# Squared sums tile by tile and a store in four parts, in a two-layer decoder trunk

## The chip, the cores and the metric

The kernel runs on one core of a Trainium2 chip. The metric is the device time of one execution in microseconds: before the change 3164.01 us, median of two runs (3163.38 to 3164.64).

## The reference

The program computes two layers of a decoder trunk on X of 512 tokens by 1024 channels, with a memory of 256 tokens. Each layer has three residual steps, and each step begins with an RMS norm over the channels:

```
rmsnorm(x, g) = x * rsqrt(mean(x * x, axis=-1) + 1e-6) * g
x = x + merged(rmsnorm(x)) @ w_out                       # three branches, merged by gates
x = x + cross_attention(rmsnorm(x), rmsnorm(mem)) @ wo
x = x + swiglu(rmsnorm(x))                               # layer 0; top-2-of-8 experts in layer 1
return rmsnorm(x, final_norm_g)
```

So there are nine norms: one of the input X; in each layer one of the memory, one of X ahead of the cross attention and one of X ahead of the FFN; one of X between the layers; and the final one. A norm needs the sum of squares over all 1024 channels before it can scale any of them.

## The kernel before

X is held transposed: eight tiles of 128 channels (partitions) by 512 tokens. A sum over channels is a product with a matrix of ones on TensorE, which adds up over the eight tiles in one PSUM bank. `norm` on ScalarE (line 1025) loads the table set that holds Ln and Exp, squares tile after tile into two buffers, tA and tE in turn, and hands each to `sumsq` on TensorE (line 615); a buffer is squared into again once its product is done. Then `rsqrt` (line 1015) makes rinv by Ln and Exp. VectorE's `norm` (line 1316) multiplies X by the gain and rinv, ScalarE rounds that to its high part h_hi, VectorE subtracts to get the low part h_lo. Line 1614 does the same for the router in layer 1, and line 1822 makes the output tiles.

The products that follow are done in three passes, high by low, low by high and high by high (`prod3`, lines 485 to 489). The weights stream in units of 512 KB through a ring of four slots: the queue of SP loads a unit (line 381), ScalarE copies its high part (`high`, line 1035), GpSimd subtracts for the low part (line 428), TensorE uses both, and frees the slot for the unit four later. In the expert stages VectorE takes over GpSimd's part (line 1698).

Every engine has its own program, in the order written, and semaphores between them set the rest. Around the change that order is as follows.

- **Third gate and memory norm.** For eight n, TensorE makes a gate unit and half an up unit (lines 851 to 864), ScalarE takes the sigmoid (line 1203), VectorE merges and splits the result into M_hi and M_lo (lines 1539 to 1547). After the last, VectorE signals ScalarE, and `norm(memx, MEM, 3)` (line 1209) runs against `sumsq(MEM, 3)` (line 867).
- **Output projection.** Eight units M @ w_out (lines 869 to 871). For each, VectorE adds the result to its tile of X and then makes a tile of the scaled memory, N_hi and N_lo (lines 1552 to 1559). Then `norm(X)` (line 1215) against `sumsq()` (line 873), and only then four units of the memory's values (V units, lines 874 to 882), which run beside VectorE's norm.
- **Attention's output projection.** Four units of two tiles each (lines 915 to 924). VectorE adds both tiles when the unit is over (lines 1583 to 1589). Then `norm(X)` and `sumsq()`.
- **Dense FFN, layer 0.** Two parts of 33 units; the last eleven of each make eight tiles of eleven products each (lines 936 to 947), which VectorE adds to X (line 1608). Then `norm(X)` and `sumsq()` once more. ScalarE copies the next layer's first weights as its slots come free (line 1261).
- **Expert FFN, layer 1.** The last `scatter` (lines 574 to 586) makes eight tiles, and VectorE adds them (line 1818). Then the final norm, eight output tiles, and one store of 2048 KB (line 420).

## Time and profile before

| | |
|---|---|
| median of two runs | 3164.01 us |
| the profiled execution | 3164.2 us, its span 3162.4 us |
| TensorE products | 2647.8 us busy, 84% of the span |
| weight loads of TensorE | 2084.1 us, 66% |
| VectorE | 1472.3 us, 47% |
| ScalarE | 968.6 us, 31% |
| GpSimd | 705.9 us, 22% |
| mean granted TensorE clock | 0.909 |

The span is the time from the first to the last record of the profile, and the profiled execution's own time is 1.8 us longer. Engines are named PE, PEld (weight loads), DVE (VectorE), ACT (ScalarE), POOL (GpSimd) and SP. Busy shares are means over stages with different limits, so a stretch is read by its own rows. The chain of waits that the page prints holds only the last VectorE instruction here, so the order around a norm is read from the timeline.

### The profile page before, as it was taken

Reading aid. Unit: us, or ns where it says so; the run is one execution under the profiler, and the core shown is the slowest. Engines: PE = TensorE matmul, PEld = TensorE weight load, DVE = VectorE, ACT = ScalarE, POOL = GpSimd, SP = SyncE. Lnnn points to the kernel's source line nnn. Section 1 sums busy time; section 2 is a strip of 40 time slices with the busy share of each in tenths; the row PEclk is TensorE's granted clock in tenths of the full one; section 3 lists DMA queues with packets and bytes.
Section 4 is the critical chain, followed back from the end, with each engine's and each line's share of the span. In section 5 each row is a group of like instructions: output and inputs, shape, how many; then the busy total and the mean of one; then the engine's idle time right before and its main releaser. Section 6 shows DMA issues by size and latency. Waiting matters only on the chain. (4 is left out here: it accounts for less than half of the span.)

```text
span 3162.4 us, 54045 instructions
## 1 busy us (share of the span) xinstructions
PE 2647.8 (84%) x17712; PEld 2084.1 (66%) x17712; DVE 1472.3 (47%) x2156; ACT 968.6 (31%) x1411; POOL 705.9 (22%) x498
## 2 busy tenths in 40 slices
PE   3768888898669999966789888977689999999997
PEld 1536766676446788744467666655388888888885
DVE  4235465444322212133364744462255676666664
ACT  2213123122223222121231322232234445444452
POOL 1103122142212344321021211332102112111120
PEclk8879999999779999987899999997778999999998
DMA  3101011121111222210010111221114556554551
GB/s 127 40 0 64 32 56 52 37 93 61 67 34 67 87 92 95 80 47 34 14 61 29 67 35 55 80 73 47 40 60 168 170 185 200 173 176 161 180 193 74
DMA packets 72224, 269.17 MB, mean 85 GB/s; under 512 B 8224, under 2 KB 8480, under 8 KB 71328
## 3 DMA queue, kind: packets, MB, share of 16 engines
q1 hardware_dynamic: 71680, 263.77, 24.8%
q8 instruction: 148, 2.42, 0.3%
q10 hardware_dynamic: 288, 2.10, 0.2%
q14 instruction: 108, 0.88, 0.1%
HBM read 263.73 MB, written 2.10 MB: 84 GB/s over the span
## 5 line engine op out<-in xcount | busy, mean ns | idle before, releaser
L428 POOL TENSOR_TENSOR w_lo<-raw,w_hi 128x1024 fp32r<-128x1024 f32 x230 | 563.3, 2449 | 1715.1 <-POOLq L427 1715.1
L1039 ACT ACTIVATE w_hi<-raw 128x1024 fp32r<-128x1024 f32 x490 | 510.9, 1057 | 725.7 <-ACTq L1038 724.9
L487 PE MATMUL ps<-h_hi,w_lo 128*128 128x512 f32 x1152 | 488.0, 424 | 74.2 <-PEq L497 45.3
L489 PE MATMUL ps<-h_hi,w_hi 128*128 128x512 f32 x1152 | 471.2, 409 | 0.0
L488 PE MATMUL ps<-h_lo,w_hi 128*128 128x512 f32 x1152 | 471.0, 409 | 0.0
L1698 DVE TENSOR_TENSOR w_lo<-raw,w_hi 128x1024 fp32r<-128x1024 f32 x260 | 347.1, 1335 | 86.3 <-DVEq L1697 85.8
L520 PE MATMUL ps<-B_lo,w_hi 128*128 128x320 f32 x1232 | 337.1, 349 | 0.0
L487 PEld LDWEIGHTS ps<-h_hi,w_lo 128*128 128x128 f32 x1152 | 227.5, 197 | 149.0 <-issue 93.9
L519 PE MATMUL ps<-B_lo,w_lo 128*128 128x160 f32 x1232 | 301.8, 245 | 0.0
L489 PEld LDWEIGHTS ps<-h_hi,w_hi 128*128 128x128 f32 x1152 | 226.6, 197 | 55.5
L488 PEld LDWEIGHTS ps<-h_lo,w_hi 128*128 128x128 f32 x1152 | 227.7, 198 | 51.9 <-issue 0.5
L1010 ACT ACTIVATE AR<-ps 128x512 f32<-128x512 f32 (+5 forms) x184 | 97.1, 528 | 478.3 <-ACTq L1138 183.6
L519 PEld LDWEIGHTS ps<-B_lo,w_lo 128*128 128x128 f32 x1232 | 239.0, 194 | 0.0
L626 PE MATMUL ps<-AR 64*64 64x64 f32 x4992 | 196.4, 225 | 48.6 <-PEq L792 44.2
L520 PEld LDWEIGHTS ps<-B_lo,w_hi 128*128 128x128 f32 x1232 | 235.8, 191 | 0.0
L626 PEld LDWEIGHTS ps<-AR 64*64 64x64 f32 x4992 | 173.5, 139 | 89.6 <-issue 87.3
L463 POOL TENSOR_TENSOR tC<-tB,tD 128x160 f32<-128x160 f32 x88 | 46.6, 530 | 604.1 <-POOLq L462 604.1
L487 PE MATMUL ps<-B_hi,w_lo 128*128 128x512 f32 x192 | 86.9, 453 | 26.1 <-PEq L504 21.2
L619 PE MATMUL ps<-tA,C 128*128 128x512 f32 (+1 forms) x72 | 45.1, 716 | 72.9 <-PEq L618 72.8
L1600 DVE TENSOR_TENSOR tC<-tB,ps 128x512 f32<-128x512 f32 x22 | 15.1, 688 | 159.2 <-DVEq L1599 159.2
L488 PE MATMUL ps<-B_lo,w_hi 128*128 128x512 f32 x192 | 82.0, 427 | 0.0
L489 PE MATMUL ps<-B_hi,w_hi 128*128 128x512 f32 x192 | 81.3, 423 | 0.0
(364 smaller groups left out, 4182.5 us busy)
## 6 DMA issues: line engine op xcount, KB each, us to landing
raw<-wst SPq DMA_DIRECT2D x490, 512.0 KB, 3.3
X<-x_t SPq DMA_DIRECT2D x1, 2048.0 KB, 13.8
AR<-mem_t ACTq DMA_DIRECT2D x2, 1024.0 KB, 4.8
out_t<-AR SPq DMA_DIRECT2D x1, 2048.0 KB, 6.3
C<-cst SPq DMA_DIRECT2D x1, 1773.5 KB, 7.5
wsmall<-wsm SPq DMA_DIRECT2D x1, 448.0 KB, 14.0
tD<-pos SPq DMA_DIRECT2D x1, 256.0 KB, 9.3
vecs<-vec SPq DMA_DIRECT2D x1, 99.0 KB, 13.7
```

Of the source, the lines that this page charges most:

```text
L428: nc.gpsimd.tensor_tensor(w_lo[:, s, :], raw[:, s, :], w_hi[:, s, :].bitcast(F32), ALU.subtract).then_inc(pool_own, 1)
L463: nc.gpsimd.tensor_tensor(hid[f % 2], gu[f % 2], low[f % 2], ALU.mult).then_inc(pool_own, 1)
L487: mm(acc, wlo, xhi, start=start, stop=False)
L488: mm(acc, whi, xlo, start=False, stop=False)
L489: return mm(acc, whi, xhi, start=False, stop=stop)
L519: mm(front, wlo, hg[:, k, 0:CAP], start=False, stop=False)
L520: last = mm(both, whi, hg[:, k, :], start=False, stop=k == KT - 1)
L619: mm(ps[:, b, 0:n], C[:, C_ONE:C_ONE + P], (tA, tE)[k % 2][:, 0:n], start=(k == 0), stop=(k == KT - 1)).then_inc(to_act, 1)
L626: last = mm(o(q), a(q), b(q), start=True, stop=True)
L1010: nc.scalar.activation(out, in_, f, **kw).then_inc(act_own, 1)
L1039: nc.scalar.activation(w_hi[:, s, :], raw[:, s, :], ACT.Copy).then_inc(to[s], 1)
L1698: v(V.tensor_tensor(w_lo[:, s, :], raw[:, s, :], w_hi[:, s, :].bitcast(F32), ALU.subtract), split_full[s], raw_free[s])
```

## The change

For eight of the nine norms (all but that of the input) the squares and their sums are taken one tile at a time, inside the stream of products that makes the tiles. New on ScalarE are `square`, `tile_square`, which waits for VectorE's x_act, and `root`; new on TensorE is `sum_tile`. The square of a tile alternates between tA and tB (for the memory, tA and tE), and the sum of tile k - 1 stands behind the products of tile k. The memory's eight squares are taken during the third gate.

The loops over the output projection's units are unrolled on ScalarE and TensorE. The projection of the scaled memory now stands ahead of the addition to X on VectorE, and the sum of X's last tile stands behind the first V unit. In the attention's output projection VectorE adds each tile when its own products are over. The table set of Ln and Exp is loaded once for both norms of a layer's middle, ahead of the dense part's last units, and ahead of the last experts' outputs. At the end of layer 0 three of the four weight copies for layer 1 now follow `root`, and so does the last copy in the attention's output projection. The store is issued in four parts of two tiles each. The core of the diff:

```diff
--- before.py
+++ after.py
@@ -324,6 +324,9 @@
         gate_act = sem("gate_act")
+        x_act = sem("x_act")
+        sq_full = sem("sq_full")
+        sq_free = sem("sq_free")
         up_dve = sem("up_dve")
@@ -353,6 +356,9 @@
+        def squares(k, n=SEQ):
+            return (tA, tB if n == SEQ else tE)[k % 2][:, 0:n]
         def gate_slot(it, n, b):
@@ -416,9 +422,10 @@
                 load(v % RING, ebase + e * PART_UNITS + 2 * FT + v)
-            sp.wait_ge(dve_sp, 1).then_inc(dve_sp, -1)
-            sp.dma_start(out_t, final).then_inc(store_out, 16)
-            sp.wait_ge(store_out, 16)
+            for k in range(0, KT, 2):
+                sp.wait_ge(dve_sp, 1).then_inc(dve_sp, -1)
+                sp.dma_start(out_t[:, k:k + 2, :], final[:, k:k + 2, :]).then_inc(store_out, 16)
+            sp.wait_ge(store_out, 16 * KT // 2)
@@ -571,10 +578,12 @@
-            def scatter(x):
+            def scatter(x, sums=False):
...
                     b = 2 + f % 4
+                    if sums and f > 2:
+                        sum_tile(f - 3, 6)
                     if f % 4 == 0:
@@ -618,6 +627,12 @@
                        start=(k == 0), stop=(k == KT - 1)).then_inc(to_act, 1)
+            def sum_tile(k, b, n=SEQ):
+                pe.wait_ge(sq_full, 1).then_inc(sq_full, -1)
+                mm(ps[:, b, 0:n], C[:, C_ONE:C_ONE + P], squares(k, n),
+                   start=(k == 0), stop=(k == KT - 1)).then_inc(sq_free, 1)
@@ -862,16 +877,20 @@
                     last.then_inc(to_dve, 1)
+                    if n:
+                        sum_tile(n - 1, 4, MEM)
+                sum_tile(KT - 1, 4, MEM)
                 for b in range(2, 4):
                     take(b)
-                sumsq(MEM, 3)
                 pe.wait_ge(dve_pe, 1).then_inc(dve_pe, -1)
-                with pe.Fori(0, KT // RING):
-                    for s in range(RING):
-                        unit(s, s % 2, M_hi, M_lo).then_inc(to_dve, 1)
-                sumsq()
+                for u in range(KT):
+                    unit(u % RING, u % 2, M_hi, M_lo).then_inc(to_dve, 1)
+                    if u:
+                        sum_tile(u - 1, 2)
                 for u in range(4):
+                    if u == 1:
+                        sum_tile(KT - 1, 2)
                     pe.wait_ge(split_full[u], 1).then_inc(split_full[u], -1)
@@ -921,9 +940,13 @@
                                          B_hi[:, k, :], B_lo[:, k, :], k == 0, k == 3)
-                    last.then_inc(to_dve, 1)
-                sumsq()
+                        last.then_inc(to_dve, 1)
+                    if u:
+                        for j in range(2):
+                            sum_tile(2 * u - 2 + j, 4)
+                for j in range(2):
+                    sum_tile(KT - 2 + j, 4)
                 if lay % 2 == 0:
@@ -945,7 +968,9 @@
                             last.then_inc(to_dve, 1)
-                    sumsq()
+                            if part == DENSE_PARTS - 1 and d:
+                                sum_tile(d - 1, 2)
+                    sum_tile(KT - 1, 2)
                     continue
@@ -999,8 +1024,10 @@
                     down(f % RING, f, hh[1], (f - 1) % RING if f else None)
-                scatter(PT[1])
-                sumsq()
+                take(6)
+                scatter(PT[1], sums=True)
+                for k in range(KT - 3, KT):
+                    sum_tile(k, 6)
@@ -1030,6 +1057,22 @@
                     act.wait_ge(to_act, 1).then_inc(to_act, -1)
+                rsqrt(rinv[:, 0:n], ps[:, b, 0:n], 1.0 / D, act_dve)
+            def square(x, k, n=SEQ):
+                if k >= 2:
+                    act.wait_ge(sq_free, 1).then_inc(sq_free, -1)
+                fn(squares(k, n), x[:, k, :], ACT.Square, sq_full)
+            def tile_square(k):
+                act.wait_ge(x_act, 1).then_inc(x_act, -1)
+                square(X, k)
+            def root(b, n=SEQ):
+                act.wait_ge(sq_free, 2).then_inc(sq_free, -2)
                 rsqrt(rinv[:, 0:n], ps[:, b, 0:n], 1.0 / D, act_dve)
@@ -1204,15 +1247,15 @@
                         high(s)
-                act.wait_ge(dve_act, 1).then_inc(dve_act, -1)
-                act.wait_ge(load_mem, 16).then_inc(load_mem, -16)
-                norm(memx, MEM, 3)
-                with act.Fori(0, KT // RING):
-                    for s in range(RING):
-                        high(s)
-                act.wait_ge(dve_act, 1).then_inc(dve_act, -1)
-                norm(X)
+                        if i == h == 0:
+                            act.wait_ge(load_mem, 16).then_inc(load_mem, -16)
+                        square(memx, 2 * i + h, MEM)
+                act.preload_act_table_set("natural_log_exp_and_others")
+                root(4, MEM)
+                for u in range(KT):
+                    tile_square(u)
+                    high(u % RING)
+                root(2)
                 for u in range(4):
@@ -1242,28 +1285,39 @@
                 head(None)
-                for s in range(RING):
-                    high(s)
-                act.wait_ge(dve_act, 1).then_inc(dve_act, -1)
-                norm(X)
+                for u in range(RING):
+                    for j in range(2):
+                        tile_square(2 * u + j)
+                    if u == RING - 1:
+                        root(4)
+                    high(u)
                 if lay % 2 == 0:
...
                         f = u % (3 * FT)
-                        nxt = (u + RING if u + RING < DENSE_UNITS else u + RING - DENSE_UNITS) % RING
+                        nxt = (u + RING) % RING
                         if f < 2 * FT and f % 2 == 0:
...
                             fn(tB[:, :], ps[:, 0, :], ACT.Silu, acc_free[0], act_dve)
-                        high(nxt)
+                        done = [d for d in range(KT) if (FT * d + FT - 1) // KT == f - 2 * FT] if u >= 3 * FT else []
+                        if u == 5 * FT:
+                            act.preload_act_table_set("natural_log_exp_and_others")
+                        if u + RING < DENSE_UNITS:
+                            high(nxt)
+                        for d in done:
+                            tile_square(d)
+                        if u == DENSE_UNITS - 2:
+                            high(0)
+                        if u == DENSE_UNITS - 1:
+                            root(2)
+                            for s in range(1, RING):
+                                high(s)
                         if f < 2 * FT and f % 2 == 1:
...
                             fn(F_hi[:, f // 2, :], tC[:, :], ACT.Copy, act_dve)
-                    act.wait_ge(dve_act, 1).then_inc(dve_act, -1)
-                    norm(X)
                     continue
@@ -1289,9 +1343,11 @@
                     high(v % RING, hi_dve)
+                act.preload_act_table_set("natural_log_exp_and_others")
                 outputs(ws[1])
-                act.wait_ge(dve_act, 1).then_inc(dve_act, -1)
-                norm(X)
+                for k in range(KT):
+                    tile_square(k)
+                root(6)
@@ -1546,18 +1602,15 @@
                 dve.sem_inc(dve_pe, 1)
-                dve.sem_inc(dve_act, 1)
                 dve.wait_ge(act_dve, 1).then_inc(act_dve, -1)
...
                 for u in range(KT):
-                    dve.wait_ge(to_dve, 1).then_inc(to_dve, -1)
-                    dve.sem_inc(split_free[u % RING], 1)
-                    v(V.tensor_tensor(X[:, u, :], X[:, u, :], ps[:, u % 2, :], ALU.add), acc_free[u % 2])
                     v(V.scalar_tensor_tensor(out=tD[:, 0:MEM], in0=memx[:, u, :], scalar=gmem[:, u:u + 1],
...
                     parts(tD[:, 0:MEM], N_hi[:, u, :], N_lo[:, u, :])
-                dve.sem_inc(dve_act, 1)
+                    dve.wait_ge(to_dve, 1).then_inc(to_dve, -1)
+                    dve.sem_inc(split_free[u % RING], 1)
+                    v(V.tensor_tensor(X[:, u, :], X[:, u, :], ps[:, u % 2, :], ALU.add), acc_free[u % 2], x_act)
@@ -1582,12 +1635,12 @@
                     b = u % 2
-                    dve.wait_ge(to_dve, 1).then_inc(to_dve, -1)
-                    dve.sem_inc(split_free[u], 1)
                     for j in range(2):
+                        dve.wait_ge(to_dve, 1).then_inc(to_dve, -1)
+                        if j:
+                            dve.sem_inc(split_free[u], 1)
                         x = X[:, 2 * u + j, :]
-                        v(V.tensor_tensor(x, x, ps[:, (b, 2 + b)[j], :], ALU.add), *((acc_free[b],) if j else ()))
-                dve.sem_inc(dve_act, 1)
+                        v(V.tensor_tensor(x, x, ps[:, (b, 2 + b)[j], :], ALU.add), x_act, *((acc_free[b],) if j else ()))
@@ -1605,8 +1658,8 @@
                                 dve.sem_inc(split_free[(base + 3 * FT - 1) % RING], 1)
-                            v(V.tensor_tensor(X[:, d, :], X[:, d, :], ps[:, d % 2, :], ALU.add), acc_free[d % 2])
-                    dve.sem_inc(dve_act, 1)
+                            v(V.tensor_tensor(X[:, d, :], X[:, d, :], ps[:, d % 2, :], ALU.add), acc_free[d % 2],
+                              *((x_act,) if part == DENSE_PARTS - 1 else ()))
                     continue
@@ -1815,14 +1868,12 @@
                     dve.wait_ge(to_dve, 1).then_inc(to_dve, -1)
-                    v(V.tensor_tensor(X[:, f, :], X[:, f, :], ps[:, 2 + f % 4, :], ALU.add), acc_free[2 + f % 4])
-                dve.sem_inc(dve_act, 1)
+                    v(V.tensor_tensor(X[:, f, :], X[:, f, :], ps[:, 2 + f % 4, :], ALU.add), acc_free[2 + f % 4], x_act)
             dve.wait_ge(act_dve, 1).then_inc(act_dve, -1)
...
                                          scalar=vecs[:, V_FING + k:V_FING + k + 1],
-                                         in1=rinv[:, :], op0=ALU.mult, op1=ALU.mult))
-            dve.sem_inc(dve_sp, 1)
+                                         in1=rinv[:, :], op0=ALU.mult, op1=ALU.mult), *((dve_sp,) if k % 2 else ()))
...
```

## Rows read from the trace of the kernel before

**Rows 1.** The page's costly groups, whole span, all squared-sum products that read tA.
```profile
L619 PE MATMUL ps<-tA,C 128*128 128x512 f32 (+1 forms) x72 | 45.1, 716 | 72.9 <-PEq L618 72.8
```
The columns are: line, engine, operation, output from inputs, shapes and count, then busy us and mean ns of one, then idle us of the engine just before and what ended most of it.

**Rows 2.** Timeline, layer 0, third gate's end to output projection's start.
```profile
704.15 0.40 PE L489 MATMUL ps<-B_hi,w_hi 128*128 128x512 f32 x1
...
709.15 0.69 DVE L1311 TENSOR_TENSOR M_lo<-tC,M_hi 128x512 fp32r<-128x512 f32 x1
...
712.24 1.19 PE L619 MATMUL ps<-tA,C 128*128 128x256 f32 x2 [7.69 <-PEq L618]
...
718.54 0.67 PE L619 MATMUL ps<-tE,C 128*128 128x256 f32 x2
719.11 0.47 PE L487 MATMUL ps<-M_hi,w_lo 128*128 128x512 f32 x1
...
719.42 0.40 PE L488 MATMUL ps<-M_lo,w_hi 128*128 128x512 f32 x1
```
The columns are: start in us, duration in us, engine, line, operation, output from inputs, shapes and count; in brackets the engine's idle time before it and what ended it. One fp32 product is recorded as two passes (x2).

**Rows 3.** Timeline, layer 0, projection's end to the start of the attention-input norm.
```profile
763.76 0.39 PE L489 MATMUL ps<-M_hi,w_hi 128*128 128x512 f32 x1
...
771.15 2.04 PE L619 MATMUL ps<-tA,C 128*128 128x512 f32 x2 [7.00 <-PEq L618]
...
779.08 0.63 ACT L1010 ACTIVATE tE<-X 128x512 f32<-128x512 f32 x1 [0.58 <-ACTq L1029]
779.97 1.10 PE L619 MATMUL ps<-tE,C 128*128 128x512 f32 x2
...
781.13 0.40 PE L488 MATMUL ps<-w_lo,N_hi 128*128 128x512 f32 x1
781.19 0.69 ACT L1010 ACTIVATE rinv<-ps,C 128x512 f32<-128x512 f32 x1 [1.48 <-ACTq L1032]
...
782.88 0.75 DVE L1322 SCALAR_TENSOR_TENSOR tB<-X,vecs,rinv 128x512 f32<-128x512 f32 x1 [14.17 <-DVEq L1319]
```

**Rows 4.** Timeline, inside that norm, and the first query product behind it.
```profile
787.10 2.41 POOL L428 TENSOR_TENSOR w_lo<-raw,w_hi 128x1024 fp32r<-128x1024 f32 x1 [19.10 <-POOLq L427]
787.17 2.88 DVE L1322 SCALAR_TENSOR_TENSOR tC<-X,vecs,rinv 128x512 f32<-128x512 f32 x1 [0.24 <-DVEq L1304]
...
803.16 0.76 PE L487 MATMUL ps<-h_hi,w_lo 128*128 128x512 f32 x1 [10.86 <-PEq L497]
```

**Rows 5.** Windows: busy us (instructions) by engine, granted clock, DMA share, GB/s.
```profile
712.20:716.40 4.20, 4.16 (x9) 2.38 (x10) 0.00 (x0) 1.64 (x5) 0.00 (x0) 0.50 0.41 125
719.10:764.10 45.00, 45.00 (x193) 35.95 (x192) 27.37 (x29) 8.34 (x9) 16.83 (x7) 1.00 0.22 72
...
803.20:808.60 5.40, 5.40 (x13) 4.24 (x14) 0.00 (x0) 0.65 (x1) 2.37 (x1) 0.50 0.16 44
```
After the window and its length come PE, PEld, DVE, ACT and POOL, then the granted clock as a share of 2.4 GHz.

**Rows 6.** Timeline, layer 0, end of the attention's output projection and FFN-input norm.
```profile
943.62 0.40 PE L489 MATMUL ps<-B_hi,w_hi 128*128 128x512 f32 x1
...
960.34 0.75 DVE L1322 SCALAR_TENSOR_TENSOR tB<-X,vecs,rinv 128x512 f32<-128x512 f32 x1 [14.56 <-DVEq L1319]
...
962.10 0.69 DVE L1328 TENSOR_TENSOR h_lo<-tB,h_hi 128x512 fp32r<-128x512 f32 x1 [0.34 <-DVEq L1327]
```

**Rows 7.** Timeline, layer 1, the router's products behind its FFN-input norm.
```profile
2291.79 12.36 PE L954 MATMUL ps<-wsmall,AR 128*128 128x8 f32 x64 [2.71 <-PEq L951]
```

**Rows 8.** Timeline, end of layer 0 and the norm that opens layer 1.
```profile
1352.67 0.40 PE L489 MATMUL ps<-F_hi,w_hi 128*128 128x512 f32 x1
...
1353.34 2.95 ACT L1039 ACTIVATE w_hi<-raw 128x1024 fp32r<-128x1024 f32 x3 [4.69 <-ACTq L1038]
...
1370.09 0.75 DVE L1322 SCALAR_TENSOR_TENSOR tB<-X,vecs,rinv 128x512 f32<-128x512 f32 x1 [16.09 <-DVEq L1319]
```

**Rows 9.** Timeline, end of layer 1: X's first tile, the eight output tiles.
```profile
3126.28 0.69 DVE L1818 TENSOR_TENSOR X<-X,ps 128x512 f32<-128x512 f32 x1 [0.44 <-DVEq L1817]
...
3148.41 7.04 DVE L1822 SCALAR_TENSOR_TENSOR AR<-X,vecs,rinv 128x512 f32<-128x512 f32 x8 [14.16 <-DVEq L1820]
```

**Rows 10.** DMA issues: count, KB each, median us from issue to landing.
```profile
raw<-wst SPq DMA_DIRECT2D x490, 512.0 KB, 3.3
...
out_t<-AR SPq DMA_DIRECT2D x1, 2048.0 KB, 6.3
```

## The prediction

> **What bounds the kernel now.** I read the page's list of costly groups first, then the timeline of all engines around each norm, then busy time and granted clock by windows, then the DMA list. The group of squared-sum products [rows 1] stands out by its idle time: TensorE waits 72.9 us in front of the first products of these groups, beside 45.1 us of products from tA alone. A norm is a stretch in which everything else is over and TensorE, ScalarE and VectorE hand one tile to and fro. The change touches eight of the nine norms: four in each layer (memory, attention input, FFN input, end of layer). The layers' rows agree to about 1 us, so rows of layer 0 stand for both.
>
> **Prices read off the rows.** From the start of the last squared-sum product to the next norm's first VectorE instruction: 782.88 - 779.97 = 2.9 us. From the start of a square on ScalarE to its product: 779.97 - 779.08 = 0.89 us; from a product's start to ScalarE's next step, 781.19 - 779.97 = 1.22 us. In a stream, one 512-column sum costs what lies between its start and the second product after it, less one product: 781.13 - 779.97 - 0.23 = 0.93 us. The record lasts 1.10, my upper bound; I take 0.93, since it is a start-to-start figure [rows 3]. For 256 columns the same subtraction gives 719.42 - 718.54 - 0.23 = 0.65 us [rows 2], and half of 0.93 is 0.47; I take 0.5.
>
> **Memory norm and attention-input norm (A, once in each layer).** Before: the last product of the third gate ends at 704.55 and the memory's squares start only when VectorE is done at 709.84; after eight squares and sums the output projection starts at 719.11 [rows 2]. It ends at 764.15, then an equal wait of 7.00 us and eight sums follow, and the norm starts at 782.88 [rows 3]: 78.3 us in all. After: six 256-column sums in the gate stream before its last product, 6 x 0.5 = 3.0. The two others fall into VectorE's 5.3 us after the last product (704.55 to 709.84), so projection starts 5.4 us after it. The projection itself takes 45.0, with 6 x 0.93 = 5.6 of sums in it. After its last product: sum 6 (0.93), one V unit of 12 products x 0.233 = 2.8, sum 7 to norm 2.9, together 6.6. Total 65.6; gain 12.7. From there to the first query product the work is unchanged (20.3 us, 782.88 to 803.16 [rows 3, 4]), and the TensorE idle in it only moves.
> A cost on the other side: the clock. When the first memory sum started after 7.69 us of idleness [rows 2], the granted clock was 0.50, that is 1.2 GHz, through the 4.2 us of those sums, and again 0.50 for 5.4 us at the start of the query product [rows 5]. Before, the projection ran at 1.00 from its start, behind sums that had already passed the low stretch; now TensorE has two short sums in 5.4 us and the projection may start at the low level. At half speed 4.2 to 5.4 us lose 2.1 to 2.7. Nearest bound on the other side is nothing, where the sums keep the level. I take 2.0 in each layer. A: 2 x (12.7 - 2.0) = 21.4.
>
> **FFN-input norm (B).** Before: products end at 944.02, norm starts at 960.34, 16.3 us [rows 6]. After: four sums in the stream (3.7), two more behind the last product. Square 6 can start only when sum 4 has freed its buffer, 1.22 after the last product; sum 6 at 2.1, sum 7 at 3.05, norm at 5.95. Total 9.7; gain 6.6. Then something is given back. The last weight copy on ScalarE, formerly ahead of the norm, now follows the root, and GpSimd's subtraction behind it falls into the norm. What that does shows in layer 0: VectorE's scaling, 0.75 us alone [rows 3], took 2.88 us where it started 0.07 us behind a GpSimd subtraction of 2.41 and ended half a microsecond behind it [rows 4]. So one VectorE instruction costs 2.1 more; the first h_lo came 2.45 after the norm's start [rows 6] and would come at about 4.1. In layer 0, gain 6.6 - 1.65 = 5.0. In layer 1 eight scalings run ahead of the router, which needs a tile each 12.36 / 8 = 1.55 us [rows 7]: of 2.1 some 0.9 reaches it, and the gain is 6.0 - 0.9 = 5.1. B: 10.1.
> The Trainium skill, "SBUF — State Buffer", section "SBUF: two separate sides", says this is an exclusive lock that the first comer holds for a whole instruction, against a VectorE instruction with two SBUF inputs. By that rule, the trace agrees (2.88 against 2.41). Were B and C priced without it, the sum would be about 7 us better.
>
> **End of layer 0 (C).** Before: 1353.07 to 1370.09, 17.0 us; ScalarE made three weight copies (2.95 us) while nothing else needed it [rows 8]. After: six sums in the stream (5.6), X's last tile, its square and sum 7 at 2.1, norm at 5.0: 10.6, gain 6.4. But all three copies now stand between the root and the first h_hi: 2.95 less 0.9 in which h_hi would wait anyway, some 2.0. And three GpSimd subtractions run inside layer 1's first norm. The first meets VectorE waiting; the two others cost 2 x 2.1 = 4.2. Left: 6.4 - 6.2 = 0.2. Bounds: +4.4 if VectorE slips between them, -1.5 if all three cost.
>
> **Final norm and store (E).** Before, X's first tile is being added at 3126.28 and the first output tile starts at 3148.41 [rows 9]. After: sum 0 at 3126.97 + 0.3 + 0.89 = 3128.2; five sums and five scatter tiles (4 x 0.23) alternate, 5 x 1.84, to 3137.4; last addition, square and start of sum 7 at 3139.5; outputs at 3142.4. Gain 6.0. The table load moves ahead of four copies for which ScalarE waits anyway. The eight outputs take 7.04 as before, and from their end to the span's end were 3162.4 - 3155.45 = 7.0, of which 6.3 the 2048 KB store. A 512 KB transfer lands in 3.3 (median of 490 loads) [rows 10]; the parts come 1.8 us apart and only the last is seen: gain 3.0. On the dear side each part waits for the one before, 3144.4 + 4 x 3.3 = 3157.6, and 4.4 of it are lost. The added semaphore increments take 0.2. E: 8.8.
> The Trainium skill, "DMA: Bandwidth & Descriptors", section "Rules for kernel authors", advises against this cut: coalesce, 1 MiB or more a transfer. By its figures (an estimate: 2.0 + 524 KB / 436 GB/s) one part takes 3.2; the trace's 3.3 agrees.
>
> **Other edits at nothing.** The projection's loops are unrolled on two engines; no gap shows at their turns (192 products in 45.0 us). The x_act increments lie on VectorE, which is idle before each next product. The weight copies of A and B wait up to 2 us longer for a square; their slots are needed four units later, over 20 us.
>
> **Sum.** 21.4 + 10.1 + 0.2 + 8.8 = 40.5. The profiled execution took 3164.2 (span 3162.4 and 1.8 around it), 0.2 above the median: 3164.2 - 40.5 = 3123.7, less 0.2: **3123.5 us**.
>
> **Rivals.**
> Kind lock (12%): VectorE slips in between GpSimd's subtractions. C keeps 4.4, B 2.6 more: 3123.5 - 6.8 = 3117. For it: three short gaps. Against it: the 2.88 us of [rows 4].
> Stingy ends (12%): sums cost 1.10 and 0.65 (31 wide and 12 narrow in the streams, 7 us), a second VectorE instruction blocks in B (4), the stores queue (4.4): 3139 with all of it, 3131 with half.
> Slower (3%): the sums in the streams wait for their squares. A sum stands in TensorE's queue ahead of the next products, so its wait is paid in full; the square stands behind a weight copy on ScalarE. There are 43 such sums (2 x 16 in A and B, 6 in C, 5 in E). With 0.94 us each the gain is gone; at 1.5 each 3123.5 + 64.5 = 3188, slower. Against it: sums are one tile behind, 8 us in the gates, and a copy and a square take 1.7.
> Does not do what it says (5%): squares are late everywhere and the sums still run last; only eight table loads of 1.3 and the store are won: about 3151.
> Clock (4%): with less waiting, all half-speed stretches behind eight norms go as well, 8 x 2.7 = 21.6: 3102; with the kind lock just below 2%. Against it: the 10.86 us idle ahead of the query product [rows 4] stays and grows.
>
> **Numbers.** The forecast (64%) spans 3116 to 3131 with its own bounds: clock +4 or -1.4, tile price, store. Range 3111 to 3137: it takes in both lock cases and leaves out the last three. A measurement here tells about 2% (63 us) from no change. Faster by over that needs under 3100.7: 5%. Within: 92%. Slower: 3%.
>
> **What would show it.** Right: norm starts 65 to 68 us behind the gate's last product; no TensorE idle of 7 us ahead of squared sums; VectorE instructions of 2 to 3 us in B's and C's norms beside GpSimd; layer 1's first unit ending hardly earlier against the dense products; four store issues 1.8 us apart, span ending 4 us behind the last output. Wrong: a TensorE wait at sum_tile inside a stream, a projection that keeps or loses more than 2.7 us to the clock, or an end of layer 0 that is over 4 us shorter.

## The result, and the profile after

The changed kernel takes 3118.77 us (median of two runs, 3116.84 to 3120.69), the kernel before 3164.01. The ratio is 0.9857, with a 95% interval of 0.9815 to 0.9899: 45 us less. That is clear of no change, but less than the 2% from which a kernel is called faster here. Five later runs of it gave 3116.54 us and 0.9849 (0.9836 to 0.9863). The forecast was 3123.5 us with a range of 3111 to 3137; the measured gain is 5 to 7 us larger than the 40.5 forecast.

The profiled execution has a span of 3115.0 us, where before it was 3162.4. First its timeline in layer 0, from the last product of the third gate to the first query product (start in us, duration in us, engine, line, operation, then in brackets the idle time before it and what ended it). These rows answer to [rows 2, 3, 4].

```profile
708.82 0.39 PE L496 MATMUL ps<-B_hi,w_hi 128*128 128x512 f32 x1
...
712.05 0.67 PE L634 MATMUL ps<-tE,C 128*128 128x256 f32 x2 [2.41 <-PEq L633]
715.11 0.77 PE L494 MATMUL ps<-M_hi,w_lo 128*128 128x512 f32 x1 [2.39 <-PEq L501]
...
727.81 1.02 PE L634 MATMUL ps<-tA,C 128*128 128x512 f32 x2
...
728.90 0.40 PE L495 MATMUL ps<-M_lo,w_hi 128*128 128x512 f32 x1
...
770.28 1.02 PE L634 MATMUL ps<-tB,C 128*128 128x512 f32 x2
...
773.12 0.75 DVE L1378 SCALAR_TENSOR_TENSOR tB<-X,vecs,rinv 128x512 f32<-128x512 f32 x1 [5.42 <-DVEq L1375]
...
777.33 2.41 POOL L435 TENSOR_TENSOR w_lo<-raw,w_hi 128x1024 fp32r<-128x1024 f32 x1 [4.58 <-POOLq L434]
777.40 2.88 DVE L1378 SCALAR_TENSOR_TENSOR tC<-X,vecs,rinv 128x512 f32<-128x512 f32 x1 [0.24 <-DVEq L1360]
...
793.42 0.77 PE L494 MATMUL ps<-h_hi,w_lo 128*128 128x512 f32 x1 [13.70 <-PEq L504]
```

The projection starts 5.9 us behind the gate's last product (before: 14.6). Its sums stand in the stream without a wait: from the start of a sum to the start of the second product behind it, less one product, is 728.90 - 727.81 - 0.23 = 0.86 us for one of 512 columns. The norm starts 2.84 us behind the start of the last sum, and from there to the first query product it is 20.30 us, as before. The wait of TensorE in front of that product has grown from 10.86 to 13.70 us.

The windows around the projection's start (columns as in [rows 5]):

```profile
709.60:715.10 5.50, 0.71 (x3) 0.32 (x3) 4.62 (x5) 4.36 (x6) 3.96 (x2) 0.97 0.07 12
715.10:718.20 3.10, 3.09 (x7) 2.48 (x8) 2.66 (x4) 0.00 (x0) 1.62 (x1) 0.50 0.49 159
718.20:721.20 3.00, 3.00 (x14) 2.41 (x13) 0.19 (x1) 0.00 (x0) 0.00 (x0) 1.00 0.49 169
```

TensorE worked 0.71 us of 5.5, and the clock granted to the projection's first 3.1 us was 0.50, that is 1.2 GHz. It then returned to 1.00.

The timeline of the FFN-input norm of layer 0 (answers to [rows 6]) and, behind the dots, of the norm that opens layer 1 (answers to [rows 8]):

```profile
938.55 0.39 PE L496 MATMUL ps<-B_hi,w_hi 128*128 128x512 f32 x1
...
944.70 0.75 DVE L1378 SCALAR_TENSOR_TENSOR tB<-X,vecs,rinv 128x512 f32<-128x512 f32 x1 [4.82 <-DVEq L1375]
...
946.03 2.34 POOL L435 TENSOR_TENSOR w_lo<-raw,w_hi 128x1024 fp32r<-128x1024 f32 x1 [7.81 <-POOLq L434]
946.63 2.29 DVE L1384 TENSOR_TENSOR h_lo<-tB,h_hi 128x512 fp32r<-128x512 f32 x1 [0.51 <-DVEq L1383]
...
1343.09 0.39 PE L496 MATMUL ps<-F_hi,w_hi 128*128 128x512 f32 x1
...
1348.66 0.75 DVE L1378 SCALAR_TENSOR_TENSOR tB<-X,vecs,rinv 128x512 f32<-128x512 f32 x1 [4.24 <-DVEq L1375]
1348.75 2.95 ACT L1082 ACTIVATE w_hi<-raw 128x1024 fp32r<-128x1024 f32 x3 [0.35 <-ACTq L1081]
...
1352.47 0.69 DVE L1384 TENSOR_TENSOR h_lo<-tB,h_hi 128x512 fp32r<-128x512 f32 x1 [2.40 <-DVEq L1383]
1352.77 2.62 POOL L435 TENSOR_TENSOR w_lo<-raw,w_hi 128x1024 fp32r<-128x1024 f32 x1 [0.43 <-POOLq L434]
1353.40 2.52 DVE L1378 SCALAR_TENSOR_TENSOR tB<-X,vecs,rinv 128x512 f32<-128x512 f32 x1 [0.24 <-DVEq L1360]
...
1355.81 2.34 POOL L435 TENSOR_TENSOR w_lo<-raw,w_hi 128x1024 fp32r<-128x1024 f32 x1 [0.43 <-POOLq L434]
1355.85 2.85 DVE L1384 TENSOR_TENSOR h_lo<-tC,h_hi 128x512 fp32r<-128x512 f32 x1
```

In both, VectorE instructions that take 0.7 us alone take 2.3 to 2.9 beside a GpSimd subtraction. I call that the lock below. The stretch between the gate and the projection holds one more, in both kernels: VectorE's rounding of the last M tile takes 2.34 us beside a subtraction (it starts at 711.33, before at 706.67), where the one of the tile before takes 0.43. At the end of layer 0 ScalarE's three copies stand in front of the first h_hi. The first subtraction behind them meets VectorE waiting, the two others hold it.

The first eight of the router's 64 products in layer 1 (answers to [rows 7]) and the end of the kernel (answers to [rows 9, 10]). The last row is from the list of DMA issues.

```profile
2254.51 1.84 PE L979 MATMUL ps<-wsmall,AR 128*128 128x8 f32 x8 [2.71 <-PEq L976]
...
3087.86 0.69 DVE L1871 TENSOR_TENSOR X<-X,ps 128x512 f32<-128x512 f32 x1 [0.44 <-DVEq L1870]
...
3104.35 1.65 DVE L1874 SCALAR_TENSOR_TENSOR AR<-X,vecs,rinv 128x512 f32<-128x512 f32 x2 [4.24 <-DVEq L1872]
...
3110.02 1.65 DVE L1874 SCALAR_TENSOR_TENSOR AR<-X,vecs,rinv 128x512 f32<-128x512 f32 x2 [0.24 <-DVEq L1360]
...
out_t<-AR SPq DMA_DIRECT2D x4, 512.0 KB, 2.6
```

The outputs start 16.5 us behind X's first added tile (before: 22.1) and the span ends 3.3 us behind the last of them (before: 7.0). The router's 64 products now take 13.85 us (2254.51 to 2268.36) instead of 12.36. The windows at their start, the kernel before first and the changed kernel second (there they start at 2291.79 and at 2254.51):

```profile
2289.00:2293.00 4.00, 1.29 (x12) 1.24 (x12) 2.11 (x4) 1.32 (x2) 0.00 (x0) 1.00 0.00 0
2254.50:2258.50 4.00, 3.99 (x19) 4.00 (x19) 4.00 (x4) 0.26 (x1) 2.36 (x1) 0.50 0.01 2
```

**The sum, stage by stage.** Sums that the change put in the stream ahead of a stage's start are counted to the stage.

| Stage | Before, us | After, us | Gain | Forecast |
|---|---|---|---|---|
| A, layer 0: last gate product to first query product | 98.6 | 84.2 + 6 x 0.43 | 11.8 | 10.7 |
| A, layer 1 (2033.82 to 2133.36; 2019.15 to 2103.57) | 99.5 | 84.4 + 2.6 | 12.5 | 10.7 |
| B, layer 0: last product to end of the first h_lo | 18.8 | 10.0 + 4 x 0.86 | 5.4 | 5.0 |
| B, layer 1: last product (2275.07; 2247.85) to the router's end | 29.1 | 20.5 + 3.4 | 5.1 | 5.1 |
| C: last product to the end of layer 1's first two units | 37.0 | 31.1 + 6 x 0.86 | 0.7 | 0.2 |
| E: X's first tile to the outputs; the outputs; to the span's end | 22.1; 7.0; 7.0 | 16.5; 7.3; 3.3 | 9.0 | 8.8 |

That is 44.5 us. The spans differ by 47.4; the other 2.9 lie in the stretches between these stages, which differ by 0.9 to 2.6 us each between the two executions, one way or the other.

### The profile page after: what moved, and what is told of

Its sections match the earlier page's. It is cut to its first block and busy times, and to the rows that moved or that the text cites. A ratio compares the mean times of both kernels' runs of the same rounds, so it can differ in the third digit from the quotient of the medians.

```text
span 3115.0 us, 54111 instructions
## 1 busy us (share of the span) xinstructions
PE 2636.3 (85%) x17712; PEld 2089.4 (67%) x17712; DVE 1454.8 (47%) x2156; ACT 961.3 (31%) x1407; POOL 704.4 (23%) x498
## 5 line engine op out<-in xcount | busy, mean ns | idle before, releaser
L494 PE MATMUL ps<-B_hi,w_lo 128*128 128x512 f32 x192 | 86.8, 452 | 25.4 <-PEq L511 20.5
L494 PE MATMUL ps<-F_hi,w_lo 128*128 128x512 f32 x176 | 73.3, 416 | 10.3 <-PEq L965 10.3
```

Source lines behind the costliest of these rows:

```text
L494: mm(acc, wlo, xhi, start=start, stop=False)
```

## The experiments

All ratios are to the kernel before, run beside them. "The changed kernel" is 3116.54 us here, its profiled span 3113.9. Executions of one kernel spread over 2 to 11 us, so a difference of a few us is read in the trace, between two events of one stage. The edits are shown by their main lines; dots stand for what is left out.

**The changed kernel again.**

> The changed kernel as it is, as the ruler for the others: ratio to the kernel before 0.9857 (3118.8 of 3164.0 us), and 0.987 or 0.984 would still be the same kernel (its two runs lay 3.8 us apart). Every theory expects the same here; the later runs are read as differences from this one.

Measured: 3116.54 us, ratio 0.9849 (0.9836 to 0.9863), the same kernel as expected.

**One store.** 
```
-            for k in range(0, KT, 2):
-                sp.wait_ge(dve_sp, 1).then_inc(dve_sp, -1)
-                sp.dma_start(out_t[:, k:k + 2, :], final[:, k:k + 2, :]).then_inc(store_out, 16)
...
+            sp.wait_ge(dve_sp, KT // 2).then_inc(dve_sp, -KT // 2)
+            sp.dma_start(out_t, final).then_inc(store_out, 16)
```


> The changed kernel, with the output stored in one transfer again after the last scaled tile. My theory (the last store's length is what the end waits for: last output to the end of the span 7.0 us with one store before, 3.3 us with four after): 3.7 us more than the changed kernel, 3.0 to 4.2. Rival, the stores share one queue and their fixed part is paid once anyway, so that the 3.7 came from elsewhere: within 1 us of the changed kernel.

Measured: 3119.62 us, 0.9861 (0.9846 to 0.9876), 3.1 us more; the profiled span is 2.7 longer. Its row in the waits of SP's queue (waited for, us in total, times, longest):

```profile
SPq L142 <- DMA out_t<-AR: 6.0, 1, 6.0
```

The changed kernel has 2.3 in that row. The four-part store is worth 3.7 us in the traces and about 3 by the times. The rival, that the gain came from elsewhere, falls.

**Every sum twice.**
```
+                mm(ps[:, b, 0:n], C[:, C_ONE:C_ONE + P], squares(k, n), start=(k == 0), stop=False)
                 mm(ps[:, b, 0:n], C[:, C_ONE:C_ONE + P], squares(k, n),
-                   start=(k == 0), stop=(k == KT - 1)).then_inc(sq_free, 1)
+                   start=False, stop=(k == KT - 1)).then_inc(sq_free, 1)
...
-                rsqrt(rinv[:, 0:n], ps[:, b, 0:n], 1.0 / D, act_dve)
+                rsqrt(rinv[:, 0:n], ps[:, b, 0:n], 0.5 / D, act_dve)
```


> Every sum of a squared tile is issued as two products instead of one, and the scale of the root is halved, so the result is the same. My theory (a sum placed in the stream of products costs its full length there, 0.86 us for 512 columns and 0.43 us for 256, since TensorE does not wait at those places): some 33 wide sums x 0.86 + 14 narrow x 0.43 = 34 us more than the changed kernel, range 28 to 42 with those at the ends of the stages. Rival, the sums ride in waits that TensorE has anyway: under 10 us more. Rival, the second product also moves the clock or the ring of weights: over 50 us more.

Measured: 3162.11 us, 0.9995 (0.9986 to 1.0004): 45.6 us more, and 49.3 more in the span. Timeline, the third gate's last product, the projection's first, and both products of one sum in the projection:

```profile
710.49 0.39 PE L496 MATMUL ps<-B_hi,w_hi 128*128 128x512 f32 x1
...
716.79 0.77 PE L494 MATMUL ps<-M_hi,w_lo 128*128 128x512 f32 x1 [1.54 <-PEq L501]
...
730.02 1.02 PE L634 MATMUL ps<-tA,C 128*128 128x512 f32 x2
730.88 1.02 PE L635 MATMUL ps<-tA,C 128*128 128x512 f32 x2
```

The second starts 0.86 us behind the first. The kernel has 48 wide and 16 narrow sums, and 48 x 0.86 + 16 x 0.43 = 48.2 us lies between the two measured figures. My 33 and 14 left out those at the ends of the stages. But not every sum is paid in full. The two narrow ones behind the gate ride in TensorE's wait: the projection starts 5.9 us behind the gate in this kernel too (716.79 - 710.88). Behind the FFN-input norm's last product four doubled sums cost 2.9 us instead of 3.4 (norm at 8.68 instead of 5.76), and at the end of layer 0 two cost 0.9 instead of 1.7 (6.04 instead of 5.18). That is some 3.6 us of the 48.2 over both layers, which leaves 44.6 beside the 45.6 of the times. Doubled sums eat the whole gain of the change: a sum inside the stream is paid, and what the change wins is the rest of the chain.

**The memory's sums behind the gate again.**
```
-                    if n:
-                        sum_tile(n - 1, 4, MEM)
-                sum_tile(KT - 1, 4, MEM)
...
+                sumsq(MEM, 3)
...
-                        square(memx, 2 * i + h, MEM)
...
-                root(4, MEM)
...
+                norm(memx, MEM, 3)
```


> The changed kernel with the memory's squares and sums after the third gate again, as eight squares in a row on ScalarE each followed by its sum, before the first projection's products; the other edits stay. My theory (the memory's sums in the gate cost 8 x 0.43 = 3.4 us of the stream and take away the 8-step chain of square and sum): the chain before ran from 5.4 us after the gate's last product; per layer about 6 us more, 12 us over both layers (8 to 16). Rival, the time before the projection is set by VectorE's last two gate tiles (5.9 us behind the last product) and the memory's root is off the path, as the projection does not need it: then moving it back costs only what delays the projection, 0 to 4 us over both layers.

Measured: 3115.91 us, 0.9847 (0.9834 to 0.9861), no difference. Timeline, layer 0:

```profile
704.59 0.40 PE L496 MATMUL ps<-B_hi,w_hi 128*128 128x512 f32 x1
...
709.25 1.19 PE L628 MATMUL ps<-tA,C 128*128 128x256 f32 x2 [4.26 <-PEq L627]
...
715.83 0.47 PE L494 MATMUL ps<-M_hi,w_lo 128*128 128x512 f32 x1
```

From the gate's last product to the projection it is 10.8 us, 4.9 more than in the changed kernel, but the gate no longer holds six sums (2.6), and the projection's first 48 products take 11.43 us instead of 12.86: they run at a granted clock of 1.00 from their start, behind the eight sums. 4.9 - 2.6 - 1.4 leaves 0.9 us per layer up to the first query product. Behind it, up to the end of the attention's output projection, this kernel is 1.3 and 0.7 us shorter than the changed one (144.59 and 143.35 us against 145.86 and 144.08), so that nothing is left. The rival holds in size though not by its reason: moving the memory's sums was worth next to nothing. My 12 us forgot to subtract the sums in the gate and the clock, both of which the prediction had.

This kernel also says where that stage's gain is from. It keeps an edit that came along with the sums: ScalarE no longer waits until VectorE has finished the gate. With the serial chain and that wait the distance was 14.6 [rows 2], with the chain and without the wait it is 10.8. I put the 3.7 us per layer between them to the wait, the one edit that is left in this stretch; no run takes it back alone.

**The attention-input norm's sums behind the projection again.**
```
-                    if u:
-                        sum_tile(u - 1, 2)
+                sumsq()
...
-                    tile_square(u)
+                    act.wait_ge(x_act, 1).then_inc(x_act, -1)
                     high(u % RING)
-                root(2)
+                norm(X)
```


> The changed kernel, with the squares and sums of the attention-input norm made in a row behind the first projection's last product again, in both layers; all else stays. My theory (this norm's chain of eight squares and sums is what the largest term of the gain removed; the memory's part was worth nothing): 9 to 13 us more per layer, 18 to 26 us more in all, 22 if one value is wanted. Rival, the chain lay beside the four units that project the memory's values and beside their copies: under 8 us more in all. Rival, the kernel gained by the memory's sums together with these and neither alone, so that undoing one undoes all: 26 to 40 us more.

Measured: 3122.90 us, 0.9865 (0.9850 to 0.9880): 6.4 us more, 7.9 in the span. Timeline, layer 0:

```profile
758.89 0.40 PE L496 MATMUL ps<-M_hi,w_hi 128*128 128x512 f32 x1
...
763.99 2.05 PE L628 MATMUL ps<-tA,C 128*128 128x512 f32 x2 [4.71 <-PEq L627]
...
775.68 0.75 DVE L1374 SCALAR_TENSOR_TENSOR tB<-X,vecs,rinv 128x512 f32<-128x512 f32 x1 [15.47 <-DVEq L1371]
```

Projection's end to the norm is 16.4 us here and 18.7 before [rows 3]. TensorE's wait ahead of the first sum is 4.71, not 7.00: again a removed wait (VectorE now scales the memory tile ahead of X's tile, and ScalarE waits for X's tile alone) gives 2.3 us without one of this norm's sums moved. The move itself gives, from the gate's last product to the first query product, 89.1 - 84.25 = 4.8 us in layer 0 and 4.9 in layer 1. Not all of it arrives: the stretch behind, up to the end of the attention's output projection, is 144.26 and 142.53 us here against 145.86 and 144.08 in the changed kernel, though the edit does not touch it. That leaves 3.3 us per layer, and twice that is about the 6.4 of the times. Why that stretch follows what stands ahead of it was not found; TensorE's products in it are busy 101.1 us instead of 103.5 in layer 0. The total lies in the range of my first rival, under 8 us. I expected 9 to 13 per layer, which is the whole of stage A: the same slip, the sums in the stream not subtracted and the waits' share counted to the sums.

**The fourth slot's copy behind the FFN-input norm.**
```
-                    if u == RING - 1:
-                        root(4)
-                    high(u)
+                    if u < RING - 1:
+                        high(u)
+                root(4)
                 if lay % 2 == 0:
                     for k in range(KT):
                         norm_high(k)
+                    high(RING - 1)
...
+                high(RING - 1)
```


> The changed kernel, with the copy of the fourth weight slot moved from just before the FFN-input norm to behind it, in both layers (layer 0: behind the eight high parts; layer 1: behind the router's copies). My theory (this copy's GpSimd subtraction makes VectorE's first low part take 2.3 us instead of 0.7 us, and the fourth unit is needed only some 17 us later): 1.6 us less in layer 0 and 0.9 to 1.5 us in layer 1, 2.5 to 3 us less in all. Rival, the norm is set by ScalarE's alternation, or the copy meets VectorE at another place: 0 to 1 us less. Rival, GpSimd takes the slots in order, so that the fourth unit is late and TensorE waits for it: 1 to 4 us more.

Measured: 3118.67 us, 0.9845 (0.9831 to 0.9858), no difference where I expected 2.5 to 3 us less; span 3111.6. Timeline, layer 0, then layer 1:

```profile
946.50 0.69 DVE L1386 TENSOR_TENSOR h_lo<-tB,h_hi 128x512 fp32r<-128x512 f32 x1 [0.34 <-DVEq L1385]
...
2253.67 5.39 DVE L1669 SCALAR_TENSOR_TENSOR AR<-X,vecs,rinv 128x512 f32<-128x512 f32 x8 [4.83 <-DVEq L1667]
```

The lock is gone in both layers: the first h_lo takes 0.69 us instead of 2.29, eight scalings 5.39 instead of 7.54. In layer 0 it ends 1.8 us earlier. Whether that arrives at the end of the layer is open: the rest of it varies by 2 us between kernels that do not differ there. In layer 1 the router still takes 13.79 us. So its 1.5 us more do not come from the lock, to which I had put them.

**Extra products ahead of the router.** 
```
+                for _ in range(10 if lay % 2 else 0):
+                    mm(ps[:, 7, :], B_hi[:, 0, 0:P], B_hi[:, 0, :], start=True, stop=True)
```


> The changed kernel, with ten extra products into an unused bank between the eighth sum and the router's products in layer 1 (2.3 us in a gap of 2.7 us; their result is not used). My theory (the router's 13.85 us against 12.36 us before come from the clock, 0.50 from its first product on, where it was 1.00 for the first 1.5 us before; the copy of the fourth slot moved away left it at 13.79 us): 0.8 to 1.5 us less, and the router's products 12.4 to 13.0 us. Rival, the clock does not go by those 2.7 us: router unchanged and 0 to 0.3 us more.

Measured: 3116.76 us, 0.9845 (0.9832 to 0.9858), no difference. Timeline, then two windows:

```profile
2255.42 6.86 DVE L1669 SCALAR_TENSOR_TENSOR AR<-X,vecs,rinv 128x512 f32<-128x512 f32 x7 [4.83 <-DVEq L1667]
2256.31 1.92 PE L981 MATMUL ps<-wsmall,AR 128*128 128x8 f32 x16 [0.44 <-PEq L978]
2256.74 2.34 POOL L435 TENSOR_TENSOR w_lo<-raw,w_hi 128x1024 fp32r<-128x1024 f32 x1 [7.82 <-POOLq L434]
2259.77 2.48 PE L981 MATMUL ps<-wsmall,AR 128*128 128x8 f32 x11 [1.54 <-PEq L978]
```
```profile
2256.30:2258.30 2.00, 1.92 (x16) 1.84 (x16) 2.00 (x2) 0.26 (x1) 1.56 (x1) 1.00 0.01 4
2259.70:2263.70 4.00, 3.93 (x19) 3.96 (x19) 3.24 (x5) 0.00 (x0) 0.00 (x0) 0.50 0.37 131
```

The clock was held: the first 16 products take 1.92 us at 1.00, where the changed kernel needs 1.84 us for 8. Then TensorE waits 1.54 us for the tile that the lock delays, and behind that wait the clock is 0.50. The router's end comes 13.84 us behind its start, as before the edit (13.85). The total is that of my rival, but not by its reason, since the clock did go by the gap. Clock and lock cover each other here: at half speed the router is slower than the locked VectorE, at full speed it has to wait for it. Each remedy alone gives nothing.

**Extra products ahead of the projection.**
```
+                for _ in range(8):
+                    mm(ps[:, 5, :], h_hi[:, 1, 0:P], h_hi[:, 0, :], start=True, stop=True)
                 sum_tile(KT - 1, 4, MEM)
+                for _ in range(8):
+                    mm(ps[:, 5, :], h_hi[:, 1, 0:P], h_hi[:, 0, :], start=True, stop=True)
```


> The changed kernel, with eight extra products into an unused bank in each of the two gaps of 2.4 us before the first projection (16 x 0.22 us per layer, both layers; their result is not used). My theory (the clock falls to 0.50 for the first 3.1 us of the projection, because TensorE stood in those gaps; with the memory's sums moved back there the same 48 products took 11.4 us instead of 12.9): about 1.4 us less per layer, 2 to 3 us less in all. Rival, the clock is not set by those gaps: 0 to 1 us more, from the products. Rival, the extra products delay the eighth sum or the projection's start: 1 to 2 us more per layer.

Measured: 3112.71 us, 0.9827 (0.9813 to 0.9840). A window in layer 0, just behind the projection's start at 714.77:

```profile
715.00:718.00 3.00, 3.00 (x14) 2.40 (x14) 2.56 (x4) 0.00 (x0) 1.41 (x1) 1.00 0.53 165
```

The projection starts 5.9 us behind the gate, as without the edit, but at a granted clock of 1.00, and its first 48 products take 11.43 us instead of 12.86: 1.4 us per layer, as expected. The medians' 3.8 us and the ratios' 7 hold more than that. In the trace the stretch from the first query product to the end of the attention's output projection is shorter too, by 1.5 and 1.9 us, as in the two kernels with sums put back. By this pair of traces it was the waiting of TensorE that left the projection's start at the low clock.

**All four copies ahead of the norm at the end of layer 0.**
```
-                        if u + RING < DENSE_UNITS:
+                        if u < DENSE_UNITS - 1:
                             high(nxt)
...
-                        if u == DENSE_UNITS - 2:
-                            high(0)
                         if u == DENSE_UNITS - 1:
+                            high(1)
                             root(2)
-                            for s in range(1, RING):
-                                high(s)
```


> The changed kernel, with the four weight copies at the end of layer 0 (ScalarE's high parts and GpSimd's low parts) made in the order 2, 3, 0, 1 as the last products free the slots, all ahead of the root, instead of one before and three behind it. My theory (of the 6.4 us that the norm at the end of layer 0 gained, the three copies ahead of the first h_hi give back 2.9 us, and two meetings of GpSimd's subtraction with VectorE's low parts 1.8 and 2.1 us more; products end to the end of the first two units measured 31.1 us): 5 to 6.5 us less than the changed kernel, first h_hi within 0.9 us of the norm's start. Rival, the weights land too late, or the squares queue behind the copies, so that the norm starts later by what the copies took: within 1.5 us of the changed kernel. Rival, the next stage was bound by the ring of weights and only moves its wait: 0 to 2 us less.

The loads and GpSimd's subtractions take the slots in the same new order, 2, 3, 0, 1.

Measured: 3111.67 us, 0.9818 (0.9804 to 0.9831). Timeline:

```profile
1346.39 1.10 PE L638 MATMUL ps<-tB,C 128*128 128x512 f32 x2 [1.40 <-PEq L637]
1346.48 1.06 ACT L1086 ACTIVATE w_hi<-raw 128x1024 fp32r<-128x1024 f32 x1 [0.35 <-ACTq L1085]
...
1349.30 1.30 DVE L1379 SCALAR_TENSOR_TENSOR tB<-X,vecs,rinv 128x512 f32<-128x512 f32 x1 [4.24 <-DVEq L1376]
...
1351.61 0.69 DVE L1385 TENSOR_TENSOR h_lo<-tB,h_hi 128x512 fp32r<-128x512 f32 x1 [0.34 <-DVEq L1384]
```

The copy of slot 1 fits beside the last sum, the norm starts 5.2 us behind the last product as in the changed kernel, and only its first VectorE instruction is touched (1.30). The first two units end 25.7 us behind the last product (1344.13 to 1369.81) instead of 31.1: 5.4 us, inside the expected 5 to 6.5. What stage C gave back is thereby shown.

**The query's first unit beside the norm.**
```
-                pe.wait_ge(act_pe, 1).then_inc(act_pe, -1)
                 unit(0, 0, h_hi, h_lo, fresh=True).then_inc(to_dve, 1)
+                pe.wait_ge(act_pe, 1).then_inc(act_pe, -1)
...
-                    high(u)
+                        high(2)
+                    if u != 2:
+                        high(u)
```


> The changed kernel, with TensorE's wait for the copied values moved behind the first query unit, and the copies of weight slots 2 and 3 in the attention-input norm moved behind its eight high parts, in both layers. My theory (between the norm's start and the first query product lie 20.3 us, in which TensorE stands 13.7 us: ScalarE's four weight copies of 1.1 to 2.9 us and VectorE's low parts beside GpSimd are in a row with the norm, and the first query unit then takes 5.6 us more): two copies less in the row and the first unit beside the norm give 7 to 12 us per layer, 14 to 24 us less in all. Rival, the row is set by VectorE's own sixteen operations, so that only the overlap of the first unit counts: 4 to 5 us per layer, 8 to 10 in all. Rival, the later copies make the second and third units late: under 5 us in all.

Measured: 3095.40 us, 0.9763 (0.9750 to 0.9777), 18.0 us less in the span. From the norm's start to the end of the first two units it is 22.8 us in layer 0 (775.73 to 798.56), in the changed kernel 30.5 (773.12 to 803.64), and about as much less in layer 1: some 15 of the 18 us. Two of the three locked VectorE instructions remain. The overlap of the first unit and the later copies were not run apart, so their shares are open.

**The five edits together.**

> The changed kernel with five edits together: the four weight copies at the end of layer 0 early; the fourth slot's copy behind the FFN-input norm; the eight and eight extra products in the gaps before the first projection; the first query unit beside the attention-input norm with the copies of slots 2 and 3 behind it; and ten extra products in front of the router. My theory (each acts at its own place, so they add): 5.5 + 0.3 + 2.8 + 18 + 1 = 28 us less than the changed kernel, so about 3089 us, 3083 to 3095. Rival, an edit takes what another had already hidden, so that they add to less than 20 us. Rival, the ring of weights now binds in the layers' first units: 3095 or more.

Measured: 3082.41 us, 0.9744 (0.9731 to 0.9757): 34 us less than the changed kernel, 82 less than the kernel before. That is 1 us below the expected range, so the edits add, and a little more. Part of the more is seen in the router, where both remedies now act (VectorE's eight scalings take 5.39 us again):

```profile
2220.16 11.05 PE L989 MATMUL ps<-wsmall,AR 128*128 128x8 f32 x64 [0.44 <-PEq L986]
```

11.05 us instead of 13.85, where each edit alone left it at 13.8: 2.8 us, of which I had expected 1. This kernel is faster than both, than the one before by over 2%.

**Slot 0's copy ahead of the root.** The five edits, and:
```
+                act.wait_ge(to_act, 1).then_inc(to_act, -1)
+                act.sem_inc(split_free[0], 1)
+                high(0)
                 root(2)
...
-                    if u != 2:
+                    if u % 2:
                         high(u)
```


> The same five edits, and in the attention-input norm the copy of weight slot 0 made ahead of the root instead of behind the second high part. My theory (GpSimd's subtraction of slot 0, 2.4 us, then falls beside the root, where VectorE stands, and no longer makes one scaled tile of the norm take 2.9 us instead of 0.75 us): 1 to 2 us per layer, 2 to 4 us less than the kernel with the five edits. Rival, the copy delays the root, and GpSimd's subtraction only meets the norm's first tile instead of its fourth: within 1 us of it.

Measured: 3085.81 us, 0.9751 (0.9737 to 0.9764), 3 us more than the five edits, whose own executions spread over 10 us. Timeline:

```profile
769.76 2.38 POOL L437 TENSOR_TENSOR w_lo<-raw,w_hi 128x1024 fp32r<-128x1024 f32 x1 [4.06 <-POOLq L436]
...
772.83 2.98 DVE L1393 SCALAR_TENSOR_TENSOR tB<-X,vecs,rinv 128x512 f32<-128x512 f32 x1 [5.74 <-DVEq L1390]
772.87 2.40 POOL L437 TENSOR_TENSOR w_lo<-raw,w_hi 128x1024 fp32r<-128x1024 f32 x1 [0.73 <-POOLq L436]
```

My theory missed that GpSimd was still busy with the slot before until 772.14. Its next subtraction then meets the norm's first tile, which takes 2.98 us: the rival's mechanism. The lock was moved, not removed. From the norm's start to the end of the first two units nothing is won: 21.9 us as with the five edits in layer 0, 1.2 us more in layer 1. The root comes 0.3 us later in both layers. The rest of the 3 us is not accounted for.

## Why the prediction was right, and where its steps were off

**The time** fell within the range and 4.7 us below the forecast (7 us by the later runs). Faster by over 2% did not happen. The chances do not add up as written: the three cases that the range leaves out have 3, 5 and 4%, which leaves 88 for it and not 92.

**Prices.** Last sum to norm: 2.9 forecast, 2.84 measured. A sum in the stream: I took 0.93 and 0.5 us; the traces have 0.86 and 0.43. The figure of 0.93 was read at a place where the sum was the last of a serial chain, and the product behind it was of another kind. Over the 6 x 2 narrow and 31 wide sums of the forecast this is 12 x 0.07 + 31 x 0.07 = 3.0 us, the largest part of the 4.0 us by which the stages' 44.5 exceed the 40.5 forecast. The clock's 1.2 us (below) account for the rest. Another 2.9 us of the span's gain lie outside the stages, where nothing was forecast.

**A**, forecast 21.4, measured 24.3. The mechanism was as described: projection 5.9 us behind the gate (5.4), norm 6.35 us behind the projection (6.6), norm to query unchanged at 20.30. The sign of being right, a norm 65 to 68 us behind the gate's last product, was set too high: it is 63.9. The 65.6 behind it counted the 3.0 us of sums that stand ahead of that product. The clock term was mis-sized: the low stretch was 3.1 us, not 4.2 to 5.4, and cost 1.4 us per layer (this pair of traces: 12.86 against 11.43), where I took 2.0; within my bounds of nothing and 2.7. What the prediction did not separate is what the gain consists of. By the two kernels that put the sums back and the rows before, per layer and up to the first query product, about 3.7 and 2.3 us come from removed waits of ScalarE on VectorE, 4.8 from the attention norm's sums, and 0.9 from the memory's. Of the last two, 1.6 and about 1 us are given back in the stretch behind, of which the prediction says nothing.

**B**, forecast 10.1, measured 10.5. Products to norm 5.95 forecast, 5.76 measured. The first h_lo was to end 4.1 us behind the norm's start and ended 4.2. In layer 1 the sum came out at 5.1, but by luck: the norm gained 6.6 instead of 6.0, and the router gave back 1.5 instead of 0.9. That step was also wrong in its cause. I put it to the lock, and with the lock removed the 1.5 us stayed. Before, the router's first 1.5 us ran at 1.00; now it starts at 0.50, though in both kernels TensorE waits 2.71 us ahead of it. Why the clock falls earlier now is not shown; that ten products in the wait hold it is. Lock and clock both stand there, and the longer one hides the other. No run puts the sums of B back, so its gain is read from the rows alone, as is that of C and of the final norm in E.

**C**, forecast 0.2, measured 0.7. Three copies ahead of the first h_hi, two locked VectorE instructions (2.52 and 2.85): as forecast, and the kernel that moves them gets 5.4 us back. The rival in which VectorE slips in between GpSimd's subtractions is refuted by these rows: it got one instruction in (1352.47) and was then held twice.

The Trainium skill, "SBUF — State Buffer", section "SBUF: two separate sides", calls this an exclusive lock, held for a whole instruction; by that rule, the trace agrees (2.85 us beside a subtraction of 2.34).

**E**, forecast 8.8, measured 9.0. The norm gained 5.6 (6.0), the store 3.7 in the traces and about 3 by the times (3.0), the outputs cost 0.28 (0.2). The parts took 2.6 us each, not 3.3, and did not queue.

The Trainium skill, "DMA: Bandwidth & Descriptors", section "Rules for kernel authors", names 1 MiB or more a transfer for the most bandwidth. For this store, of which the kernel's end waits only for the last part, the runs decide otherwise: with four parts of 512 KB the kernel ends 3.1 us sooner than with one of 2048.

**Rivals.** Sums waiting for their squares: no wait stands in front of a sum (L634) inside the streams of A, B, C or E, only behind the last products of a stage (0.15 to 2.41 us), and a doubled sum in the projection cost just its own length. "Does not do what it says" and the large clock case fell too; TensorE's wait ahead of the query product grew by 2.8 us, as the argument against the latter said.

## What to carry to other kernels

A reduction moved into a stream of products is paid there; the gain is the chain's hand-overs less that, so subtract the one from the other before naming a gain, and look for waits that fall away with the move, since they may be half of it, as in stage A, and may be had without it. Put back one part of a change with its removed waits as well, or the experiment measures less than the part. Where two limits stand at one place, a remedy for one measures as nothing until the other is treated too.

## What the runs showed of the hardware that I had not expected

Ten or sixteen products of no use, put into gaps of 2.4 to 2.7 us, kept the granted clock at 1.00 in the products behind them, and the gaps' ends did not move by more than 0.1 us at the projection. At the router, one wait of 1.54 us in the midst of small products (128 x 8) was followed by a clock of 0.50 to their end, though TensorE was then busy 3.93 of 4.0 us. A GpSimd subtraction that came while VectorE was at work got in ahead of VectorE's next instruction (1352.77 beside 1352.47, and VectorE's next then took 2.52 us): at the end of layer 0 both alternate, and two subtractions 0.43 us apart hold VectorE once each.
